# Later splits, a reordered memory output, and 26 more units with 512 moving columns

**Profile.** The page is one execution under the profiler, slowest core; times in us unless marked ns, Lnnn a source line. Parts: engine busy times, 40 slices in busy tenths (PEclk is TensorE's granted clock), DMA queues, the critical chain, the costliest instruction groups (busy, mean ns, idle before and its releaser), DMA issues.

```text
span 3875.0 us, 77117 instructions
## 1 busy us (share of the span) xinstructions
PE 3773.4 (97%) x31098; PEld 3479.3 (90%) x31098; DVE 2632.0 (68%) x3821; ACT 1859.8 (48%) x2436; POOL 0.2 (0%) x4
## 2 busy tenths in 40 slices
PE   8999999999998999999999999999999999999997
PEld 7999998999898889999988888888889899998896
DVE  6799866887745774677666656565766766666565
ACT  5444444445554544476355444444545433355643
POOL 0000000000000000000000000000000000000000
PEclk9999999999999999999999999999999999999999
DMA  5555544435554556444555555555564311134454
GB/s 202 174 182 184 182 145 165 153 120 207 185 182 144 196 177 235 168 163 164 185 185 186 176 188 177 185 175 190 172 226 157 124 57 47 46 121 145 162 188 138
DMA packets 99112, 634.96 MB, mean 164 GB/s; under 512 B 10864, under 2 KB 14320, under 8 KB 28720
## 3 DMA queue, kind: packets, MB, share of 16 engines
q1 hardware_dynamic: 98832, 631.00, 47.6%
HBM read 622.53 MB, written 8.42 MB: 163 GB/s over the span
## 4 chain that ended last, share of the span: by engine, by line
PE 81%; DVE 10%; ACT 4%; issue 3%; DMA 1%; DVEq 0%; ACTq 0%; SPq 0%
PE ps_gemm L334 25%; PE ps_gemm L345 25%; PE ps_gemm L347 12%; PE ps_gemm L331 6%; ACT w_hi L271 2%; DVE ring_r L277 2%; PE ps_gemm L2094 2%; PE ps_aux L2094 2%; DVE arena L1372 1%; PE ps_gemm L2053 1%; PE ps_aux L2053 1%; DVE dve_tmp L500 1%; DVE arena L1668 1%; PE ps_aux L1781 1%; PE ps_gemm L2042 1%
## 5 line engine op out<-in xcount | busy, mean ns | idle before, releaser
L277 DVE TENSOR_TENSOR ring_r<-ring,w_hi 128x1024 fp32r<-128x1024 f32 (+3 forms) x1260 | 1407.6, 1126 | 855.9 <-ACT w_hi L271 841.9
L271 ACT ACTIVATE w_hi<-ring 128x1024 fp32r<-128x1024 f32 (+3 forms) x1260 | 1220.6, 978 | 1175.1 <-PE ps_gemm L345 583.5
L345 PE MATMUL ps_gemm<-arena_r,w_hi 128*128 128x512 f32 x4992 | 1264.4, 395 | 30.1 <-ACT w_hi L271 19.6
L345 PEld LDWEIGHTS ps_gemm<-arena_r,w_hi 128*128 128x128 f32 x4992 | 900.7, 189 | 202.7 <-ACT w_hi L271 18.3
L334 PE MATMUL ps_gemm<-arena_r,w_hi 128*128 128x256 f32 (+2 forms) x6560 | 880.0, 285 | 9.9 <-ACT w_hi L271 8.7
L334 PEld LDWEIGHTS ps_gemm<-arena_r,w_hi 128*128 128x128 f32 (+2 forms) x6560 | 822.3, 190 | 21.6 <-ACT w_hi L271 14.9
L347 PEld LDWEIGHTS ps_gemm<-arena_r,ring_r 128*128 128x128 f32 x4992 | 681.6, 191 | 59.2 <-DVE ring_r L277 11.1
L347 PE MATMUL ps_gemm<-arena_r,ring_r 128*128 128x256 f32 x4992 | 699.2, 283 | 4.0 <-DVE ring_r L277 2.6
L334 PE MATMUL ps_gemm<-arena_r,ring_r 128*128 128x256 f32 (+1 forms) x3280 | 483.3, 285 | 22.1 <-DVE ring_r L277 21.7
L334 PEld LDWEIGHTS ps_gemm<-arena_r,ring_r 128*128 128x128 f32 (+1 forms) x3280 | 428.0, 191 | 33.6 <-DVE ring_r L277 32.0
L1372 DVE SCALAR_TENSOR_TENSOR arena<-arena,vecs (+15 forms) x480 | 192.3, 464 | 0.0
(11 more groups left out here) (361 smaller groups left out, 2620.8 us busy)
## 6 DMA issues: line engine op xcount, KB each, us to landing
ring<-in_ff SPq DMA_DIRECT2D x128, 1024.0 KB, 4.9
ring<-in_w_out SPq DMA_DIRECT2D x48, 1024.0 KB, 4.9
ring<-in_gate SPq DMA_DIRECT2D x32, 1024.0 KB, 5.0
ring<-in_conv_a SPq DMA_DIRECT2D x16, 1024.0 KB, 5.0
ring<-in_conv_b SPq DMA_DIRECT2D x16, 1024.0 KB, 5.0
ring<-in_gla_v SPq DMA_DIRECT2D x16, 1024.0 KB, 5.0
ring<-in_conv_z SPq DMA_DIRECT2D x16, 1024.0 KB, 5.1
ring<-in_conv_out SPq DMA_DIRECT2D x16, 1024.0 KB, 5.0
```

The costliest lines, as they stand in the source:

```text
L271: nc.scalar.activation(w_hi[q % 2][:, 0:size], ring[slot][:, part], ACT.Copy).then_inc(hi_ready, 1)
L277: nc.vector.tensor_tensor(ring_lo[slot][:, part], ring[slot][:, part], w_hi[q % 2][:, 0:size].bitcast(F32), ALU.subtract).then_inc(lo_read ...
L345: mm = nc.tensor.matmul(halves, w, r_both[:, :, kk, :], start=q == 0 and k == 0, stop=False)
```

**Old kernel.**

| | before |
|---|---|
| median of 3 runs | 3879.88 us |
| profiled execution | 3876.78 us (span 3875.0) |
| TensorE matmul busy | 3773.4 us, 97% |
| TensorE weight load busy | 3479.3 us, 90% |
| VectorE busy | 2632.0 us, 68% |
| ScalarE busy | 1859.8 us, 48% |
| mean granted clock of TensorE | 0.995 of full speed |

**Computes.**

```python
# block 1
u = silu(layernorm(causal_depthwise_conv(conv_a * sigmoid(conv_b))))
u = u * silu(conv_z);  y_conv = u @ w_conv_out + b_conv_out
...
mk, mv = split(rmsnorm(mem) @ w_mem_kv)
om = softmax(mq @ mk.T * MEM_HD ** -0.5) @ mv          # 4 heads of 128
y_mem = (om * silu(mz)) @ w_mem_out                    # 512 -> 2048
g = sigmoid(gate_pre + b_gate)                         # 3 x 2048
y = g[0] * y_conv + g[1] * y_gla + g[2] * y_mem
x = x + y @ w_out
...
# block 2
merged = sigmoid(ga) * attn + sigmoid(gb) * sgu(gelu(u_s), gelu(v_s))
x = x + merged @ w_out
ff = square(relu(rms_norm(x) @ w_ff1));  x = x + ff @ w_ff2
```

**Patch.** Four products that were narrow become wide: `conv_z` (8 units), `mem_z` (2), `sgu_u` (8) and `gate_b` (8). In all wide and all short units the epilogue comes after the second quarter of the next unit, not after the first. Where such a product splits its result, the split of a unit moves from right behind its epilogue to between the third and fourth quarters of the next unit. The memory's queries are computed ahead of its keys, the first half of the third gate moves into the memory's attention, and its second half is cut into four single units that alternate with pairs of short units of the memory's output.

```diff
-        add("gate2a", 4); add("mem_k", 2); add("mem_v", 2); add("mem_q", 2); add("gate2b", 4); add("mem_z", 2)
-        add("mem_out", 8, 4); add("w_out", 8)
+        add("mem_q", 2); add("mem_k", 2); add("mem_v", 2); add("gate2a", 4); add("mem_z", 2)
+        for c in range(4):
+            add(f"gate2b{c}", 1); add(f"mem_out{c}", 2, 4)
+        add("w_out", 8)
...
-        def unit_work(eng, quarter, g0, i2, j, epilogue, split, late):
+        def unit_work(eng, quarter, g0, i2, j, epilogue, split, late, lagged):
...
             quarter(eng, at, g, 2)
+            if lagged and not (type(i2) is int and i2 + j == 0):
+                split(i2, j - 1)
             quarter(eng, at, g, 3)
...
             if late:
                 epilogue(i2, j)
-            split(i2, j)
-
+            if not lagged:
+                split(i2, j)
...
+            if lagged:
+                split(n - 1 - (n - 1) % 2, (n - 1) % 2)
...
+                s.late = wide or units[s.g0][2] < DC
+                s.lagged = s.late and (split is not None or feeds is not None)
...
-            layer_norm_silu(CV, "conv_ln_g", "conv_ln_b", S[8], G("conv_z", H, "silu", dst=U), U, gated, lambda q: (conv_step, 4 * K31 * (q + 1)),
+            layer_norm_silu(CV, "conv_ln_g", "conv_ln_b", S[8], G("conv_z", H, "silu", dst=U, wide=True), U, gated, lambda q: (conv_step, 4 * K31 * (q + 1)),
...
-            products(G("gate2a", H, "sig", dst=Tm, bias=("b_gate", 32), wide=True),
-                     G("mem_k", MH, "copy", after=True, dst=MQ, wide=True), G("mem_v", MH, "copy", dst=MVn, natural=True),
-                     G("mem_q", H, "copy", dst=MQ, at=4, scale=float(128 ** -0.5), wide=True))
+            products(G("mem_q", H, "copy", dst=MQ, at=4, scale=float(128 ** -0.5), wide=True),
+                     G("mem_k", MH, "copy", after=True, dst=MQ, wide=True), G("mem_v", MH, "copy", dst=MVn, natural=True))
...
-                                        side=(G("gate2b", H, "sig", dst=Tm, at=8, bias=("b_gate", 40), wide=True),))
+                                        side=(G("gate2a", H, "sig", dst=Tm, bias=("b_gate", 32), wide=True),))
...
-            ending = products(G("mem_z", H, "silu_mul", dst=MQ, at=8, split=(arena_r[8], arena_r[6])),
-                     G("mem_out", pair(8, 6, 8, 12), "mul_add", after=True, dst=Y, src=Tm, split=(arena_r[4], arena_r[2])),
+            by_pairs = [g for c in range(4) for g in (
+                G(f"gate2b{c}", H, "sig", dst=Tm, at=8 + 2 * c, bias=("b_gate", 40 + 2 * c), wide=True),
+                G(f"mem_out{c}", pair(8, 6, 8, 12), "mul_add", after="mem_z" if c == 0 else False, dst=Y, at=4 * c, src=Tm, split=(arena_r[4], arena_r[2]), groups=8 if c == 3 else None))]
+            ending = products(G("mem_z", H, "silu_mul", dst=MQ, at=8, split=(arena_r[8], arena_r[6]), wide=True), *by_pairs,
...
-            side = Prod("sgu_u", H, "copy", dst=S[4])
+            side = Prod("sgu_u", H, "copy", dst=S[4], wide=True)
...
-            gate_b = Prod("gate_b", H, "gate_add", dst=Q, src=VS, split=(arena_r[3], arena_r[2]))
+            gate_b = Prod("gate_b", H, "gate_add", dst=Q, src=VS, split=(arena_r[3], arena_r[2]), wide=True)
```

More of the change, by code:

```diff
@@ L293, in unit_work, with all_units @@
                 epilogue(i2, j)
-            split(i2, j)
-        def all_units(eng, quarter, g0, n, epilogue, split, late=False):
+            if not lagged:
+                split(i2, j)
+        def all_units(eng, quarter, g0, n, epilogue, split, late=False, lagged=False):
             other = g0 + n >= len(units) or units[g0 + n][2:] != units[g0][2:]
             looped = n - 2 if other else n
+            first = 1 if lagged and looped >= 4 else 0
+            for u in range(2 * first):
+                unit_work(eng, quarter, g0, 0, u, epilogue, split, late, lagged)
             if looped >= 4:
                 assert n % 2 == 0
-                with eng.Fori(0, looped // 2, 1) as i:
+                with eng.Fori(first, looped // 2, 1) as i:
                     for j in range(2):
-                        unit_work(eng, quarter, g0, 2 * i, j, epilogue, split, late)
+                        unit_work(eng, quarter, g0, 2 * i, j, epilogue, split, late, lagged)
             else:
@@ L306, in all_units @@
             for u in range(looped, n):
-                unit_work(eng, quarter, g0, u - u % 2, u % 2, epilogue, split, late)
+                unit_work(eng, quarter, g0, u - u % 2, u % 2, epilogue, split, late, lagged)
+            if lagged:
+                split(n - 1 - (n - 1) % 2, (n - 1) % 2)
         def pe_body(pe, g0, rhs, natural, fresh=None, wide=False):
@@ L364, in build, with __init__ @@
         class Prod:
-            def __init__(s, name, rhs, kind, dst=None, src=None, bias=None, scale=1.0, natural=False, at=0, after=False, rows=P, step=2, split=None, needs_loads=False, sums=None, also=None, before=None, gain=None, feeds=None, wide=False):
+            def __init__(s, name, rhs, kind, dst=None, src=None, bias=None, scale=1.0, natural=False, at=0, after=False, rows=P, step=2, split=None, needs_loads=False, sums=None, also=None, before=None, gain=None, feeds=None, wide=False, groups=None):
                 s.g0 = st.unit
@@ L392, in __init__ @@
                     st.splits += s.n
-                    st.split_by[name] = st.split_by["last"] = (st.splits, s.n)
+                    st.split_by[name] = st.split_by["last"] = (st.splits, groups or s.n)
                 s.sums, s.sq0, s.added0 = sums, norm_base[0], st.added
@@ L456, in act @@
             def act(s, act):
-                all_units(act, round_weights, s.g0, s.n, lambda i2, j: s.act_epilogue(act, i2, j), lambda i2, j: s.act_split(act, i2, j), s.wide)
+                all_units(act, round_weights, s.g0, s.n, lambda i2, j: s.act_epilogue(act, i2, j), lambda i2, j: s.act_split(act, i2, j), s.late, s.lagged)
             def act_part(s, act, u, part):
@@ L467, in part @@
                 g = s.g0 + u
-                if part == 3 and not s.wide:
+                if part == 3 and not s.late:
                     epilogue(eng, u - u % 2, u % 2)
@@ L473, in part @@
                     quarter(eng, 0, g + 1, part - 2)
-                if part == 3 and s.wide:
+                if part == 3 and s.late:
                     epilogue(eng, u - u % 2, u % 2)
@@ L611, in dve @@
                     dve.wait_ge(bank_free, s.g0 + 2)
-                all_units(dve, rest_of_weights, s.g0, s.n, lambda i2, j: s.dve_epilogue(dve, i2, j), lambda i2, j: s.dve_split(dve, i2, j), s.wide)
+                all_units(dve, rest_of_weights, s.g0, s.n, lambda i2, j: s.dve_epilogue(dve, i2, j), lambda i2, j: s.dve_split(dve, i2, j), s.late, s.lagged)
             def dve_epilogue(s, dve, i2, j):
@@ L647, in dve_finish @@
                         dve.wait_ge(quarters_done, 4 * i2 + (4 * (s.g0 + j) + 4))
-                    nc.vector.tensor_tensor(tmp2[slot][:, :, :], ps, s.src[:, bass.ds(2 * i2 + 2 * j, 2), :], ALU.mult).then_inc(dve_mid, 1)
+                    nc.vector.tensor_tensor(tmp2[slot][:, :, :], ps, s.src[:, bass.ds(2 * i2 + (2 * j + s.at), 2), :], ALU.mult).then_inc(dve_mid, 1)
                     dve.wait_ge(dve_mid, i2 + (s.mid0 + j + 1))
@@ L677, in build, with __init__ @@
         class Run:
-            def __init__(s, *args, dve_body=None, loads=(), pre=None, dve_pre=None, loads_after=None, sp_first=None, ahead=None):
+            def __init__(s, *args, dve_body=None, loads=(), pre=None, dve_pre=None, loads_after=None, loads_at=1, sp_first=None, ahead=None):
                 s.sp_first, s.ahead = sp_first, ahead
@@ L684, in __init__ @@
                 s.dve_body, s.loads, s.pre, s.dve_pre = dve_body, loads, pre, dve_pre
-                s.loads_after = loads_after
+                s.loads_after, s.loads_at = loads_after, loads_at
                 if loads:
@@ L689, in sp @@
             def sp(s, sp):
-                late = 1 if s.loads_after else 0
+                late = s.loads_at if s.loads_after else 0
                 if s.sp_first:
@@ L694, in sp @@
                     p.sp(sp)
-                if late:
+                if s.loads_after:
                     sp.wait_ge(*s.loads_after)
@@ L1429, in block_1 @@
             _, _, o_done, oc_done = attention(MEM_HEADS, mem_qk, lambda h, s: MVn[:, s, h * P:(h + 1) * P], lambda h: MQ[:, 8 + h, :], PB, PT,
-                                        side=(G("gate2b", H, "sig", dst=Tm, at=8, bias=("b_gate", 40), wide=True),))
+                                        side=(G("gate2a", H, "sig", dst=Tm, bias=("b_gate", 32), wide=True),))
             X = S[5]
-            ending = products(G("mem_z", H, "silu_mul", dst=MQ, at=8, split=(arena_r[8], arena_r[6])),
-                     G("mem_out", pair(8, 6, 8, 12), "mul_add", after=True, dst=Y, src=Tm, split=(arena_r[4], arena_r[2])),
+            by_pairs = [g for c in range(4) for g in (
+                G(f"gate2b{c}", H, "sig", dst=Tm, at=8 + 2 * c, bias=("b_gate", 40 + 2 * c), wide=True),
```

(13 more changed lines are left out.)

**Effect.** Faster: a run takes 1.2% less time than it did.

The kernel now takes 3831.94 us (median of 4 runs, 3830.98 to 3833.59) against 3879.28 us (3877.65 to 3880.57): a ratio of 0.9879, 95% interval 0.9862 to 0.9896, or 47.3 us less.

What follows compares the result with a forecast made beforehand. The tensor engine was taken to bound the kernel where the change acts. Terms of 9 + 10 + 4 + 7 - 3 = 27 us took 3879.9 to about 3853 us, with a range of 3838 to 3871.

Steps and rivals of the forecast that it cites:

- Feed-forward: Second block, mostly where the feed-forward splits its result: later splits take 7 us from 15.3 us of waits for rounded weights.
- First output product: Output product of the first block, repeating every 12.03 us against 11.16: the later split saves 4 us.
- Memory's output: Eight units of the memory's output, filling 40.4 us: spread between four gate units, they save 10 of the 17 us.
- Columns: 26 newly wide units: 11.16 us each instead of 11.52, 9 us in all; extra PSUM read and sum off path.
- Loss for the memory's keys: Memory's keys, with two units fewer ahead of them, and the extra epilogues: 3 us given back.

**Why the direction was right and the size was not.**

The main cause of the gain is the order of work on ScalarE and VectorE. Made alone in the kernel before, it gave 3832.03 us, the time of the whole change (3831.94). Its larger part is the later split of results into high and low parts: put back right behind the epilogue in the changed kernel, it cost 38.2 us. The smaller part is the later epilogue of the short units (4 or 8 blocks of rows): putting short units back, with their splits, cost 14.1 us. The two overlap, in the splits of short units, so they add up to more than 47.3: the branch product of block 3, from its first load to its last, had gained 3.3 us by the whole change (56.2 to 52.9), and lost 5.7 with the early splits and 3.3 with the short units put back.

The mechanism was named in the forecast: the split takes ScalarE's wait for VectorE out of the way of the weights. Runs bear it out. Early, ScalarE stood 1.80 us ahead of a split in the feed-forward's second input with a rounding ready behind it, and a unit took 11.96 us in that run; late, 11.17. With only ScalarE's half of the split early, the wait was 1.79 us and the kernel 32.6 us slower.

Term by term:

- **Feed-forward: the step that failed most.** The forecast took 7 us for the later splits in the second block, about half of the 15.3 us of waits for rounded weights that the trace lists from there into block 3. The feed-forward gave 20.8 us (739.4 to 718.6), and 21.1 came back with the early split. Three things were wrong. There was no reason for a half: in the feed-forward the list went from 13.0 us to 1.6. The list misses the last feed-forward output, whose units repeated every 11.75 us (2706.11 to 2717.86) against 11.17 with no listed wait for rounded weights. And it undercounts: in the kernel before a unit lost 11.98 - 11.17 = 0.81 us while the gap between TensorE's records, in the timeline of the same kernel, was 0.56:

```profile
2158.19 1.11 PE L347 MATMUL ps_gemm<-arena_r,ring_r 128*128 128x256 f32 x8
...
2159.87 2.11 PE L345 MATMUL ps_gemm<-arena_r,w_hi 128*128 128x512 f32 x8 [0.56 <-ACT w_hi L271]
...
2161.82 1.11 PE L347 MATMUL ps_gemm<-arena_r,ring_r 128*128 128x256 f32 x8
```

The Trainium skill, "Perfetto Trace Analysis", section "Tensor Engine Instruction (MATMUL, LD_WEIGHTS)", says that the ends of TensorE's instructions are a model and not observed, so a gap between records need not be the time that was lost. Here the missing 0.25 us can be read from starts: eight matmuls of 256 columns have a record of 1.11 us, though the next eight start 0.95 us behind them where nothing waits, which hides 0.16; and the eight behind the wait took 1.95 us to the next start instead of 1.84, which is 0.11 (the two make 0.27; the 0.81 is a mean over six units). The period could be read before: with one wait less than units in each product, 21 waits at 0.81 and 7 at 0.58 us (11.75 against 11.17) make 21.1 us. The kernel before even held the comparison: its first feed-forward input, whose split already stood between quarters, ran at 11.18 us a unit, and the second at 11.98.
- **First output product: right.** 4 us were forecast; from 11.81 us a unit (1270.96 to 1353.66 us, 7 units) it came to 11.17, 5.1 us over 8 units. The 12.03 us that the forecast started from are one step, above the mean; taking 4 of the 7 us that it makes came out near, by luck.
- **Short units of block 3: left out.** The diff changes the place of the epilogue for all short units, and the forecast looked for them only in the memory. The four latent-attention products of block 3 went from 63.1 to 53.3 us, and back to 63.1 when the short units alone were put back; the branch product behind them went from 56.2 to 52.9, and back to 56.2. The gate between them seems to lose 2.1 us (106.3 to 108.4), but that goes with its granted clock, 1.00 before and 0.98 after.
- **Memory's output: half, and from another part.** 10 us were forecast for spreading the short units between the gates. The memory gained 5.3 us, and 4.5 with the order of work alone, without any spreading. In a pair each unit still took 4.42 us where its matmuls need 2.88. The chain shows where: behind a gate it goes through the gate's own epilogue for 2.69 us (1231.52 to 1234.21), and then through the short unit's. That holding more than two rounded quarters would mend it was not tried.
- **Columns: wrong.** 9 us were forecast for 26 units at 0.36 us, with the extra copy and sum off the path. With the four products narrow again the kernel took 3830.18 us, 1.8 less and inside the spread of the runs. Where TensorE set the pace, from `sgu_u` to the feed-forward, the wide form brought 5.0 us (508.3 to 503.3); in `conv_z`, where VectorE's normalisation and with it the extra sum are in the chain, four units went from 47.2 to 48.4 us, and the stretch to the fourth product behind it from 334.9 to 338.6. The extra copy and sum were off the path in the first and on it in the second.
- **Loss for the memory's keys: none seen.** The chain of the changed kernel runs through them at 2.79 us a quarter.

So the forecast's terms were 9, 10, 4, 7 and -3 us, and the measured ones are about 1, 5, 5, 21 and 0, with some 13 for the short units of block 3, which had no term. Two terms were too large (columns by 8, memory by 5), one was too small (feed-forward by 14) and one was missing (13). Single stretches differ by up to some 3 us between executions with their granted clock, so a term of 2 or 3 us shows only where the clock is compared too.

**What to carry to other kernels.**

Where an engine works in program order on two jobs, a stream that feeds the bottleneck and work that answers another engine, put a piece of the stream between the two halves of a back-and-forth: an instruction that waits holds all that is ready behind it (here 1.80 us a unit on ScalarE). Size such a stall by the period of equal units against the best period in the same trace, times the number of waits, and not by the gaps between records of a pipelined engine. When a rule in a helper changes, list all its callers: here the second largest piece lay in products that the diff never names. Before a stretch is said to have lost or gained 2 us, compare its granted clock.

**What was not expected of the hardware.**

- Eight matmuls of 512 columns take 1.84 us; sixteen of 256 take 1.92 (192 take 23.05). The wide form saves only 4% of that part, and 0.36 us a unit in all (11.52 and 11.16), and a single extra VectorE sum in the chain takes 0.69 us for 128x512.
- The lower clock level costs time in the middle of a run as well. In the kernel after the granted clock was 0.50 from 3554.5 to 3557.7 us, though TensorE's records cover 3.07 of these 3.20 us. One and the same stretch, the gate and attention of block 3, took 106.3 us at a mean granted clock of 1.00 and 109.8 at 0.97. Executions of one kernel differ with their mean: the one with every split early took 3866.62 and 3869.18 us at 0.996 and 3869.18 to 3870.09 at 0.995, and 3872.96 to 3874.76 at 0.994.
- The first product is not the same from run to run. At the start the granted clock was 0.94 of full speed over the first 30 us in the kernel before and 0.89 in the changed one, where eight wide matmuls took 3.75 us, the lower of the two clock levels, and 1.84 later; the second product's first load came at 97.3 and 99.8 us, and at 97.7 in the run with the order of work alone, which had 0.94. That is 2.5 us of difference which no part of the change explains.
